# The sums of the normalised input spread over four of the eight blocks of the first down product, and VectorE's order inside a pair changed

### What is the reference?

```
h += rmsnorm(mix)
f = square(relu(rmsnorm(h) @ w_up)) @ w_down      # w_up 1024 x 4096, w_down 4096 x 1024
h += rmsnorm(f)
```

### Which lines change?

The sums of the input are made during blocks 0, 2, 3 and 5 of group 0's down product in place of blocks 0, 1, 2 and 3, and ScalarE copies them between the two weight pieces of the block in place of behind both. Inside a pair, VectorE makes the low part of the even hidden block behind the sums for the next pair in place of ahead of this pair's `s_sigma_lo`, and writes the first half of `up_t` (the result that frees `bank_a`) ahead of `s_two_lo` of the next pair. In group 0's down product TensorE waits for each hidden block by itself and not for two together.

```diff
--- before.py
+++ after.py
@@ -315,6 +315,7 @@
         c11_ready = sem("c11_ready")
         c_ready = [sem("c21_ready"), sem("c12_ready")]
         PAIRS = KB // 2
+        X_SUMS_AT = (0, 2, 3, 5)
 
         def pair_of(g, q):
 
@@ -1063,12 +1064,11 @@
                 for i, t in enumerate((t2_hi, t3_hi, t4_hi)):
                     act.activation(t[:, k], t_raw[:, i], ACT.Copy).then_inc(xs_hi, 1)
 
-            for j in range(KB):
-                if j < KB - 2:
-                    for i in range(2):
-                        down_piece(Count(0), 2 * j + i)
-                if j < KB // 2:
-                    split_x_sums(j)
+            for j in range(KB - 2):
+                down_piece(Count(0), 2 * j)
+                if j in X_SUMS_AT:
+                    split_x_sums(X_SUMS_AT.index(j))
+                down_piece(Count(0), 2 * j + 1)
             last_pieces(Count(1))
             for g in range(1, FG - 1):
                 up_pairs(Count(g))
@@ -1611,22 +1611,24 @@
                     at_least(dve, a_read, pair + 1)
                     at_least(dve, s_used, pair * 3 + 1)
                     dve.tensor_tensor(u_two[:, :], bank_b, p1_kept[:, :], ALU.subtract).then_inc(u_made, 1)
-                    if q:
-                        up_low(group, up_t, 2 * q - 2, 2 * q)
                     sum_low(pair, 2)
                     at_least(dve, u_made, pair * 4 + 1)
                     at_least(dve, w_used, p + 2)
                     dve.tensor_tensor(u_three[:, :], bank_d, u_two[:, :], ALU.add).then_inc(u_made, 1)
                     if q < PAIRS - 1:
                         make_sums(pair + 1, p + RING)
+                    if q:
+                        up_low(group, up_t, 2 * q - 2, 2 * q)
                     at_least(dve, s_used, pair * 3 + 2)
                     at_least(dve, u_made, pair * 4 + 2)
                     dve.tensor_tensor(up_a[:, HALF:T], u_three[:, :], bank_c, ALU.subtract).then_inc(u_made, 1)
+                    if q:
+                        at_least(dve, up_split, group * KB + 2 * q)
                     dve.tensor_tensor(up_t[:, HALF:T], bank_c, u_two[:, :], ALU.subtract).then_inc(u_made, 1)
+                    at_least(dve, w_used, p + 3)
+                    dve.tensor_tensor(up_t[:, 0:HALF], bank_a, p1_kept[:, :], ALU.add).then_inc(c11_ready, 1)
                     if q < PAIRS - 1:
                         sum_low(pair + 1, 0)
-                    at_least(dve, w_used, p + 3)
-                    dve.tensor_tensor(up_t[:, 0:HALF], bank_a, p1_kept[:, :], ALU.add).then_inc(c11_ready, 1)
                     at_least(dve, w_used, p + 4)
                     dve.tensor_tensor(up_a[:, 0:HALF], bank_b, u_three[:, :], ALU.add).then_inc(c_ready[0], 1)
                     if q < PAIRS - 1:
@@ -1636,10 +1638,10 @@
                 up_low(group, up_t, KB - 2, KB)
 
             for j in range(KB):
-                if 0 < j <= KB // 2:
-                    x_sums_low(j - 1)
-                if j < KB // 2:
-                    make_x_sums(j)
+                if j - 1 in X_SUMS_AT:
+                    x_sums_low(X_SUMS_AT.index(j - 1))
+                if j in X_SUMS_AT:
+                    make_x_sums(X_SUMS_AT.index(j))
                 if j == KB - 1:
                     first_pair(Count(1))
                 keep_down_block(Count(0), j)
@@ -2102,7 +2104,7 @@
                         at_least(pe, c11_ready, pair)
                     at_least(pe, c_ready[j], pair)
                     project(group * KB + (PJ_FF + KB + j), group * (4 * KB) + (PC_FF + 2 * KB + 2 * j), mid_hi, mid_lo,
-                            input_ready=lambda k: at_least(pe, up_split, group * KB + (k // 2 * 2 + 2)))
+                            input_ready=lambda k: at_least(pe, up_split, group * KB + (k // 2 * 2 + 2 if group.const else k + 1)))
                 with pe.Fori(0, n // 2 - 1) as it:
                     for j in range(2):
                         project(group * KB + Count(PJ_FF + KB + 2 + j, [(it, 2)]),
```

### What does the profiler show before the change?

How to read it: one execution, slowest core, us unless ns; L and a number is a source line. 1 busy time by engine, 2 the same in 40 slices (tenths; PEclk the granted TensorE clock), 3 DMA queues, 4 the chain that set the end, 5 groups by cost and what they waited for, 6 DMA issues and landing times.

```text
span 1145.7 us, 23097 instructions
## 1 busy us (share of the span) xinstructions
PE 1107.4 (97%) x8360; PEld 1063.3 (93%) x8360; DVE 578.8 (51%) x1200; ACT 514.7 (45%) x1115; POOL 533.7 (47%) x456
## 2 busy tenths in 40 slices
PE   9799999999999999999999999789999999999998
PEld 7799999999889889999999989789999999999897
DVE  5566656656655541112432657866515712732755
ACT  6255555555555553231233463325614632552552
POOL 3456655565554433334445544334444434354551
PEclk9899999999999999999999999999999999999999
DMA  7233432333323322232222212213322232232123
GB/s 181 65 95 88 126 89 76 94 104 87 95 86 96 95 68 82 80 100 81 82 83 82 66 47 83 75 55 93 101 83 85 83 98 82 77 102 83 56 74 84
DMA packets 167394, 99.15 MB, mean 87 GB/s; under 512 B 8833, under 2 KB 162682, under 8 KB 167314
## 3 DMA queue, kind: packets, MB, share of 16 engines
q1 hardware_dynamic: 159570, 82.05, 25.0%
q0 software_dynamic: 7744, 16.02, 4.6%
HBM read 88.57 MB, written 11.02 MB: 87 GB/s over the span
## 4 chain that ended last, share of the span: by engine, by line
PE 63%; issue 19%; POOL 9%; DVE 5%; ACT 2%; DMA 1%; POOLq 0%; SPq 0%; ACTq 0%; DVEq 0%
PE proj L1711 45%; POOL w_lo L537 9%; PE score L1834 3%; PE proj L2030 2%; PE turn_out L1901 2%; PE turn_out L1931 2%; PE turn_out L1923 1%; PE turn_out L1870 1%; PE proj L2117 1%; PE turn_out L1928 1%; PE score L1845 1%; PE proj L1991 1%; PE proj L1791 1%; DMA x_tm<-x_prompt 1%; DVE sq_sum L1405 1%
## 5 line engine op out<-in xcount | busy, mean ns | idle before, releaser
L537 POOL TENSOR_TENSOR w_lo<-w_raw,w_hi 128x512 fp32r<-128x512 f32 x292 | 387.2, 1333 | 495.7 <-ACT w_hi L725 495.0
L725 ACT ACTIVATE w_hi<-w_raw 128x512 fp32r<-128x512 f32 x292 | 180.9, 628 | 297.5 <-PE proj L1711 266.2
L1711 PE MATMUL proj<-act_hi,w_hi 128*128 128x288 f32 x1088 | 247.0, 309 | 0.8 <-ACT wide L968 0.3
L1711 PE MATMUL proj<-act_lo,w_hi 128*128 128x288 f32 x1088 | 233.7, 297 | 0.0
L1711 PE MATMUL proj<-act_hi,w_lo 128*128 128x288 f32 x1088 | 233.3, 296 | 0.0
L1711 PEld LDWEIGHTS proj<-act_hi,w_hi 128*128 128x128 f32 x1088 | 172.6, 190 | 12.5 <-issue 7.8
L1711 PEld LDWEIGHTS proj<-act_lo,w_hi 128*128 128x128 f32 x1088 | 175.6, 189 | 0.0
L1711 PEld LDWEIGHTS proj<-act_hi,w_lo 128*128 128x128 f32 x1088 | 175.5, 189 | 0.0
L1711 PE MATMUL proj<-mid_hi,w_hi 128*128 128x288 f32 x608 | 131.7, 298 | 12.0 <-DVE wide L1536 9.8
L1711 PE MATMUL proj<-mid_hi,w_lo 128*128 128x288 f32 x608 | 131.0, 297 | 0.0
L1711 PE MATMUL proj<-mid_lo,w_hi 128*128 128x288 f32 x608 | 130.9, 296 | 0.0
(11 more groups left out here) (322 smaller groups left out, 2139.6 us busy)
## 6 DMA issues: line engine op xcount, KB each, us to landing
w_raw<-w_in SPq DMA_DIRECT2D x72, 256.0 KB, 2.9
w_raw<-w_up SPq DMA_DIRECT2D x64, 256.0 KB, 2.8
w_raw<-w_down SPq DMA_DIRECT2D x64, 256.0 KB, 2.8
w_raw<-w_gate SPq DMA_DIRECT2D x32, 256.0 KB, 2.7
w_raw<-w_branch_b SPq DMA_DIRECT2D x16, 256.0 KB, 2.8
w_raw<-w_out SPq DMA_DIRECT2D x16, 256.0 KB, 2.8
w_raw<-w_ple_gate SPq DMA_DIRECT2D x16, 256.0 KB, 2.8
out<-k_tm POOLq DMA_DIRECT2D x12, 256.0 KB, 2.8
```

Of the source, the lines that this page charges most:

```text
L537: pool.tensor_tensor(w_lo[:, slot], w_raw[:, slot], w_hi[:, slot].bitcast(F32), ALU.subtract).then_inc(lo_done, 1)
L725: act.activation(w_hi[:, slot], w_raw[:, slot], ACT.Copy).then_inc(hi_done, 1)
L1711: last = pe.matmul(out[:, h], w[:, slot, at], x[:, k, HALF * h:HALF * h + HALF], start=(k == 0 and s == 0), stop=(k == blocks - 1 and s == 2))
```

### What were the times without the change?

| | value |
|---|---|
| median of 3 runs | 1146.62 us |
| profiled execution, its own time | 1147.33 us |
| its span in the profile | 1145.7 us |
| PE busy | 1107.4 us (97%) |
| DVE busy | 578.8 us (51%) |
| ACT busy | 514.7 us (45%) |
| POOL busy | 533.7 us (47%) |
| L1711 MATMUL, the mid_hi x w_hi group | 608 instructions, mean 298 ns |

### What was predicted before the run?

The prediction took TensorE to bound the kernel, except in the first down product, where it waited for VectorE. The stage's 9.5 us and the pairs' 1.5 us summed to 11 us, giving 1135.6 us, range 1133.4 to 1139.0.

### What happened to the run time?

The edit hardly moved the run time (-0.36%).

The changed kernel has a median of 1141.71 us in 6 runs (1140.85 to 1143.76), the kernel before 1146.4 us in the 6 runs of the same comparison. The ratio is 0.9964, with a 95% interval of 0.9951 to 0.9977. So the change made the kernel faster, by 4.7 us and not by the 11 us of the forecast. The profiled execution took 1142.36 us, with a span of 1140.7 us.

The account below looks back on a forecast made before the run.

Parts of the forecast that it names:

- the kernel gains where TensorE waited for VectorE's addition, in the first down product: First down product: TensorE waited four times, 9.8 us, for the addition that frees an accumulator; spreading the sums shortens this.
- the stage gives 9.5 us: Group 0's down product: eighth block ends near 766 instead of 776.7; net of late first-pair weight sums, 9.5 us gained.
- some tenths were forecast at two blocks: Group 0's down product: TensorE loses some tenths of a microsecond at each of blocks 5 and 6.
- the same walk: First down product: VectorE's old durations in the new order; additions of blocks 1, 2, 3 end near 731, 735, 745.6.
- the low clock: First down product's worst stretch: TensorE's clock fell to 0.82; some 1.7 us counted beside the 9.8 us of waits.
- the sums for the first pair are late and hold its second product by 1.2 us: First pair after the stage: VectorE's sums (2.8 us), ScalarE's copy and first low part hold the second product about 1.2 us.
- the pairs give 1.5 us because the result that frees the bank comes 0.6 us earlier: In the pairs: the freeing result comes about 0.6 us earlier, taking most of three 0.7 us waits, 1.5 us gained.
- waiting block by block in group 0 is swallowed: Group 0's down product: waiting for each block is worth under 0.8 us, and VectorE's chain swallows it.
- late weight copies could starve TensorE: Strongest opposing case: ScalarE's weight copies behind late sums starve TensorE 3 to 4 us in four blocks, 1149 us; slower 0.02.

### Why the forecast had the direction and twice the size

In this part the stage is group 0's down product, from TensorE's last wait ahead of it to the first result of the first pair (`u_two`), and `t_lo` and `act_lo` are VectorE's low parts of the input sums and of the input, `w_lo` GpSimd's low parts of the weight pieces.

- **That the kernel gains where TensorE waited for VectorE's addition, in the first down product: right.** The waits there fell from 9.8 to 4.1 us, and the stage, cut at the same instructions, from 67.96 to 61.73 us.
- **That the stage gives 9.5 us: too much, 6.2 us measured. This is the first step that failed.** The forecast took each instruction's duration from the old order and walked them through the new one. Such durations are not properties of the instruction. A `t_lo` of VectorE takes 0.44 us alone and 1.53 us under a `w_lo` of GpSimd. The changed order of ScalarE queues weight copies behind copies of sums that are not there yet, so three pieces are released together with VectorE's low parts; GpSimd then has four subtractions in a row on them, and three `t_lo` took 4.47 and 4.43 us in place of 2.27. The additions of blocks 1 and 3 ended at 731.92 and 746.38 us against 731 and 745.6 forecast, that of block 4 only at 755.6, 2.8 us later than the same walk puts it (low parts from 747.2 to 752.0 us and 0.75 us of addition). TensorE waited 0.47, 1.41 and 2.25 us where some tenths were forecast at two blocks. The forecast had the low clock gone, too; in the profiled execution it was there again behind the last wait and cost 1.6 us. So the eighth block ended near 770.1 us and not near 766.
- **The main cause of the shortfall, shown:** VectorE's instructions with two SBUF inputs are held up by GpSimd's subtractions, and the new order of ScalarE bunches these upon them. This is the stage's part of the shortfall, 3.3 us of 6.1 in the traces; the pairs, below, are the other 2.8. With GpSimd's twelve subtractions of the stage cut to a quarter of the columns, and nothing of TensorE's, VectorE's or ScalarE's work changed, the changed kernel took 1132.55 us, 9.2 us less; all waits for an accumulator were gone and TensorE ran the stage at full clock. The kernel before with the same cut took 1139.62 us, 7.3 us less than its 1146.9. In the traces the stage alone is 6.7 us shorter in the one and 7.0 us in the other, and the rest of the difference lies ahead of it, where nothing was changed, and behind it. So these overlaps cost the stage about 7 us in either order. With ScalarE's copies of the sums put behind both weight pieces, three of the four extra overlaps in the low parts went, the wait of 2.25 us with them, and the stage was 1.8 us shorter. The kernel took 1140.33 us; that difference of 1.4 us lies within the intervals, though each of its runs was shorter than each of the changed kernel's, and only the traces show its source.
- The Trainium skill, "SBUF — State Buffer", section "Who interferes with whom", says that VectorE shares one of its two pairs of ports with GpSimd and that a VectorE instruction with two SBUF inputs contends with a GpSimd one that reads SBUF. The traces agree: `t_lo` and `act_lo` have two SBUF inputs and lasted 1.1 us longer under `w_lo`. The addition with one input in PSUM took 0.74 to 0.75 us also in the two places where a `w_lo` covered it whole (763.35 us in the kernel before, 771.17 us in the changed one).
- **That the sums for the first pair are late and hold its second product by 1.2 us: wrong in place.** That wait did not come in the changed kernel, as TensorE itself came 4 us later than forecast. The lateness showed one pair on: the pieces were converted and reloaded late, the next sums waited 0.88 us for a load that they had never waited for before, and group 1 (from its first `u_two` to that of group 2) took 97.56 us against 96.62. With the spread made and VectorE's order in the pairs left as it was, that wait was 2.65 us, group 1 took 99.19 us, 2.6 more than before, and the kernel 1142.27 us.
- **That the pairs give 1.5 us because the result that frees the bank comes 0.6 us earlier: wrong, they took 1.3 us. This is the second step that failed.** It counted the instruction that moved off the path (the low part of `s_two`, 0.6 us) and left out the one that moved onto it: the low part of the even hidden block stood before in time that VectorE spent waiting for ScalarE or for weights, and behind the sums it adds 0.67 us to the same result. With that one instruction put back the kernel took 1139.0 us, 2.7 us less (2.3 of it in the groups with pairs), and TensorE's waits for that result fell from 3.0 to 0.7 us. Group 2 and what follows it were then each 0.6 us shorter than in the kernel before, so the 0.6 us were right by themselves.
- **That waiting block by block in group 0 is swallowed: the trace agrees.** Block 2 ended 0.9 us earlier (731.58 against 732.49 us), and the next block then waited for VectorE.
- **That late weight copies could starve TensorE: not seen.** In the whole stage TensorE's weight loads waited 0.3 us for a low part. The copies did harm, but by way of GpSimd and VectorE.

In sum: 9.5 forecast for the stage and 6.2 measured, 1.5 forecast for the pairs and -1.3 measured. That is 4.9 us in the traces where the forecast had 11, and 4.7 us in the medians.

### What carries over to other kernels?

When work is moved in time, do not carry durations over: look which of them were stretched by a neighbour, and ask what the neighbour will be doing at the new place. Here the range of one VectorE instruction (0.44 to 1.54 us) was in the old trace already. An engine that waits in program order for a late input saves up its queued work and releases it in one burst, onto whatever its last result released too. And when a list of instructions is reordered to bring one result forward, count what moves ahead of it as well as what moves behind, and whether it stood in idle time before.

### What did the runs show of the hardware that was not expected?

- Overlap is paid per pair of instructions and not by a share: one GpSimd subtraction of 128x512 elements adds 1.1 us to one VectorE instruction of 0.44 or 0.76 us, and 128x128 elements add about 0.3 us (0.76 to 1.02). GpSimd pays as well: two of its subtractions took 3.1 us upon these low parts and 2.55 us at 798.05 us in the kernel before, among the pairs.
- The same wait does not always bring the clock down. With the spread alone TensorE waited 2.27 us at the same place and the window from 756 to 766 us kept a clock of 1.00; in the changed kernel's profile, after 2.25 us, it had 0.83, a part of it at the lower of its two levels (1.2 of 2.4 GHz). TensorE's waits in the stage were the same in both to 0.02 us each. What decides it stays open. The low clock cost TensorE about 1.6 us in the stage, but the execution without it was not a short one of its kernel (1143.13 us, median 1142.27), so it is not shown that this sets the runs of the changed kernel 2.9 us apart (1140.85 to 1143.76 us).
